# The second merge gate's products of the recurrence stage, moved from the turns to the end of the stage

### Which function is being tuned?

```python
q, k, v, z, a, b, xl, yl, mg = jnp.split(u @ w_in[l], split_at, axis=-1)
...
xc = (seg_dwconv1d(xb, w_conv, n_ctx, LRU_CONV // 2) + b_conv).astype(f32)
...
r = gate(w_rg, b_rg)          # sigmoid of a block-diagonal product, per direction
i = gate(w_ig, b_ig)
log_a = -LRU_C * r * jax.nn.softplus(-lam.astype(f32))[:, None, None]
a = jnp.exp(log_a)
inp = jnp.sqrt(-jnp.expm1(2.0 * log_a)) * (i * xd)
_, h = lax.associative_scan(lambda e, l: (e[0] * l[0], l[0] * e[1] + l[1]), (a, inp), axis=2)
h = from_dirs(h, n_ctx)
return (h * jax.nn.gelu(yb.astype(f32))).astype(out_dtype)
...
g_dn, g_lru = jnp.split(jax.nn.sigmoid(mg + b_merge[l]), N_BRANCH, axis=-1)
```

### What was edited?

The second merge gate (kind 3) leaves the turns. Its eight jobs come last in the order of the jobs, and turn 8 (`m == KT`) multiplies them, one behind the last tile's first gate, two behind its second, one behind its third and four behind its fourth. A turn then has 6 groups instead of 7. ScalarE's copies and evictions and VectorE's subtractions for these eight jobs move to turn 8 too.

```diff
@@ -900,11 +900,13 @@
         g_out = [sem(f"l_g_out{i}") for i in range(2)]
         block = ctx.enter_context(nc.Block())
 
-        JOBS = [(kind, m) for m in range(KT) for kind in range(4)]
+        PER_M = 3
+        JOBS = [(kind, m) for m in range(KT) for kind in range(PER_M)] + [(PER_M, m) for m in range(KT)]
+        TAIL = PER_M * KT
         BLOCK_OF = (BLK_XL, BLK_YL, BLK_MG, BLK_MG + KT)
         GROUPS_OF = (GROUPS, [(OWN_TOK, OWN)], [(OWN_TOK, OWN)], [(OWN_TOK, OWN)])
-        FIRST_GROUP, PER_TURN = (0, 4, 5, 6), 7
-        group_no = lambda kind, m, g=0: m * PER_TURN + FIRST_GROUP[kind] + g
+        FIRST_GROUP, PER_TURN = (0, 4, 5), 6
+        group_no = lambda kind, m, g=0: KT * PER_TURN + m if kind == PER_M else m * PER_TURN + FIRST_GROUP[kind] + g
         products_of = lambda n: group_no(*JOBS[n], len(GROUPS_OF[JOBS[n][0]]) - 1) + 1 if n >= 0 else 0
         GATE_COLS = ((0, 512), (512, 512), (1024, W - 1024))
         COLS = len(GATE_COLS)
@@ -927,7 +929,7 @@
                             e.dma_start(dst, src).then_inc(mask_in, 16)
                 if n == 2:
                     e.wait_ge(zero, 1)
-                if kind == 3:
+                if kind == PER_M - 1:
 
                     wait(e, gate_ps, GATES * (m - 1))
                     for b in range(2):
@@ -969,11 +971,14 @@
             for m in range(KT + 1):
                 for g in range(4):
                     if m < KT:
-                        dense(4 * m, g)
+                        dense(PER_M * m, g)
                     if m:
                         gate(m - 1, g)
+                    if m == KT:
+                        for i in ((0,), (1, 2), (3,), (4, 5, 6, 7))[g]:
+                            dense(TAIL + i, 0)
                 if m < KT:
-                    for n in range(4 * m + 1, 4 * m + 4):
+                    for n in range(PER_M * m + 1, PER_M * m + PER_M):
                         dense(n, 0)
 
         @block.vector
@@ -1055,23 +1060,31 @@
             e.memset(mask[:], 0.0).then_inc(mask_ok, 1)
             low_weight(e, w, 0)
             for m in range(TURNS):
+                if m == KT:
+                    low_weight(e, w, TAIL + 1)
+                    low_weight(e, w, TAIL + 2)
                 if m >= 2:
                     scans(m - 2)
-                for i in range(3):
+                for i in range(2):
                     if m < KT:
-                        low_weight(e, w, 4 * m + 1 + i)
-                    if i < 2 and 1 <= m <= KT:
+                        low_weight(e, w, PER_M * m + 1 + i)
+                    if m == KT:
+                        low_weight(e, w, TAIL + 3 + i)
+                    if 1 <= m <= KT:
                         if m == 1:
                             e.wait_ge(mask_in, 64)
                         keep_direction(m - 1, i)
                 if m < KT:
                     convolve(m)
-                if 4 * m + 4 < len(JOBS):
-                    low_weight(e, w, 4 * m + 4)
+                    low_weight(e, w, PER_M * m + PER_M)
                 if 1 <= m <= KT:
                     for d in range(2):
                         input_square(m - 1, d)
                         gated_input(m - 1, d)
+                        if m == KT and TAIL + 5 + d < len(JOBS):
+                            low_weight(e, w, TAIL + 5 + d)
+                if m == KT:
+                    low_weight(e, w, TAIL + 7)
 
         @block.scalar
         def _(e):
@@ -1143,26 +1156,44 @@
 
             high(0)
             for m in range(TURNS):
+                if m == KT:
+                    high(TAIL + 1)
+                    high(TAIL + 2)
                 for g in range(4):
                     if m < KT:
                         evacuate(0, m, g)
                     if 1 <= m <= KT:
                         gate(m - 1, g)
-                    if g < 3 and m < KT:
-                        high(4 * m + 1 + g)
+                    if g < 2 and m < KT:
+                        high(PER_M * m + 1 + g)
+                    if m == KT:
+                        if g:
+                            evacuate(3, g - 1)
+                        if g < 2:
+                            high(TAIL + 3 + g)
                     if g == 2 and m >= 2:
                         store(m - 2)
-                if 4 * m + 4 < len(JOBS):
-                    high(4 * m + 4)
+                if m < KT:
+                    high(PER_M * m + PER_M)
+                if m == KT:
+                    evacuate(3, 3)
+                    high(TAIL + 5)
                 if 1 <= m <= KT:
                     decays(m - 1)
                 if m < KT:
                     evacuate(1, m)
+                if m == KT:
+                    evacuate(3, 4)
+                    high(TAIL + 6)
+                    evacuate(3, 5)
+                    high(TAIL + 7)
                 if 1 <= m <= KT:
                     roots(m - 1)
                 if m < KT:
                     evacuate(2, m)
-                    evacuate(3, m)
+                if m == KT:
+                    evacuate(3, 6)
+                    evacuate(3, 7)
             for b in range(2):
                 e.wait_ge(y_out[b], 16 * KT // 2)
                 e.wait_ge(g_out[b], 16 * KT)
```

### What does the profiler show before the change?

The page is one execution under the profiler, slowest core; times in us unless marked ns, Lnnn a source line. Parts: engine busy times, 40 slices in busy tenths (PEclk is TensorE's granted clock), DMA queues, the critical chain, the costliest instruction groups (busy, mean ns, idle before and its releaser), DMA issues. The chain is left out here.

```text
span 1827.6 us, 26659 instructions; the slowest of 8 cores (1798.3 to 1827.6 us)
## 1 busy us (share of the span) xinstructions
PE 1576.5 (86%) x10286; PEld 1386.0 (76%) x10286; DVE 1046.6 (57%) x1898; ACT 906.9 (50%) x1491; POOL 353.4 (19%) x385
## 2 busy tenths in 40 slices
PE   6976999999969999932989989888988759799997
PEld 3353999999868888821878878888888759588886
DVE  0743455655445988872456556656656546666564
ACT  4310455555546888871455555565555434622222
POOL 0100000000000000001557456556555300000000
PEclk9977999999979999965899999999999969788889
DMA  7661323331142222205121030020000076166663
GB/s 242 229 218 62 121 96 124 110 124 62 49 138 75 85 83 64 61 9 173 38 85 16 10 116 18 10 103 26 15 13 7 1 242 208 47 205 231 219 231 106
DMA packets 69901, 186.01 MB, mean 102 GB/s; under 512 B 12384, under 2 KB 35040, under 8 KB 66576
## 3 DMA queue, kind: packets, MB, share of 16 engines
q1 hardware_dynamic: 59408, 158.05, 27.0%
q10 hardware_dynamic: 10368, 26.25, 3.9%
HBM read 162.69 MB, written 21.58 MB: 101 GB/s over the span
## 5 line engine op out<-in xcount | busy, mean ns | idle before, releaser
L1383 POOL TENSOR_TENSOR d_am<-d_at,d_level 128x512 fp32r<-128x512 f32 (+1 forms) x224 | 256.5, 1162 | 580.7 <-DVE d_at L1616 415.5
L1631 DVE TENSOR_TENSOR d_tt<-d_tt,d_ps_x 128x512 fp32r<-128x512 f32 (+1 forms) x192 | 123.6, 650 | 166.4 <-PE d_ps_x L1484 165.4
L612 PE MATMUL p_ps_d<-u_hi,p_w_hi 128*128 128x396 f32 (+3 forms) x640 | 199.5, 312 | 8.6 <-DVE p_w_lo L522 8.6
L612 PE MATMUL p_ps_d<-u_hi,p_w_lo 128*128 128x396 f32 (+3 forms) x640 | 197.8, 309 | 0.0
L612 PE MATMUL p_ps_d<-u_lo,p_w_hi 128*128 128x396 f32 (+3 forms) x640 | 197.1, 308 | 0.0
L1808 ACT ACTIVATE d_ut<-d_ps_u 128x512 fp32r<-128x512 f32 (+1 forms) x192 | 107.4, 571 | 176.2 <-PE d_ps_u L1489 170.2
L1803 ACT ACTIVATE d_xs<-d_ps_x 128x512 fp32r<-128x512 f32 (+1 forms) x224 | 124.6, 573 | 91.3 <-PE d_ps_x L1475 71.6
L1484 PE MATMUL d_ps_x<-d_xs,d_ut 128*128 128x256 f32 x720 | 121.9, 293 | 38.5 <-ACT d_xs L1803 36.9
L955 PE MATMUL l_ps_d<-u_hi,l_w_hi 128*128 128x256 f32 (+3 forms) x448 | 143.9, 321 | 12.7 <-DVE l_w_lo L522 12.7
L1484 PEld LDWEIGHTS d_ps_x<-d_xs,d_ut 128*128 128x128 f32 x720 | 99.7, 195 | 52.6 <-ACT d_xs L1803 52.0
L955 PE MATMUL l_ps_d<-u_hi,l_w_lo 128*128 128x256 f32 (+3 forms) x448 | 138.0, 308 | 0.0
(11 more groups left out here) (323 smaller groups left out, 3730.3 us busy)
## 6 DMA issues: line engine op xcount, KB each, us to landing
m_raw<-in_w_up SPq DMA_DIRECT2D x64, 512.0 KB, 4.3
p_raw<-in_w_in SPq DMA_DIRECT2D x32, 512.0 KB, 3.6
l_raw<-in_w_in SPq DMA_DIRECT2D x32, 512.0 KB, 3.9
m_raw<-in_w_down SPq DMA_DIRECT2D x32, 512.0 KB, 5.6
a_ada_w<-in_w_ada SPq DMA_DIRECT2D x14, 1024.0 KB, 7.6
m_raw<-in_w_merge SPq DMA_DIRECT2D x24, 512.0 KB, 13.0
g_ada_w<-in_w_ada SPq DMA_DIRECT2D x10, 1024.0 KB, 9.0
d_rbt<-decay_scratch SPq DMA_DIRECT2D x60, 128.0 KB, 4.0
```

Of the source, the lines that this page charges most:

```text
L612: mm = e.matmul(ps_d[no % 3][:, 0:width], wt[:, slot, k, :], u[:, k, c0:c0 + width], start=(i == 0), stop=(i == 3 * KT - 1))
L1383: e.tensor_tensor(by_two(am[half][:, l % 2], n), by_two(at[half], n), spread(level_mask[:, s:s + n // 2, l, :]), ALU.mult).then_inc(am_ok[ ...
L1631: e.tensor_tensor(tt[half][:, 0:n], tt[half][:, 0:n].bitcast(F32), of4(ps_x[half])[:, 0:n], ALU.add).then_inc(tt_ok[half], 1)
```

### How fast was the old version?

| what | value |
|---|---|
| median of the runs | 1827.16 us |
| profiled execution, its own time | 1829.42 us |
| its span (slowest core; all cores) | 1827.6 us (1798.3 to 1827.6) |
| busy in the span: TensorE, VectorE, ScalarE, GpSimd | 86%, 57%, 50%, 19% |
| first and last dense product of the stage start at | 523.4 us, 781.2 us |
| TensorE, VectorE, ScalarE busy in 600 to 650 us | 50.00, 43.96, 42.99 us |
| the same in 791 to 800 us | 7.51, 8.68, 5.85 us |
| the same in 800 to 810 us | 0.78, 3.49, 9.73 us |
| the same in 810 to 820 us | 0.00, 9.05, 4.65 us |
| granted clock in 600 to 650, and in 791 to 800 us | 0.93, 0.66 |

### What did the forecast say?

It took ScalarE to share the turns' limit with TensorE, and ScalarE and VectorE to be the end's chain. The end grows by 22 us, the turns give 10: +12 us, 1839 us, range 1827 to 1851.

### Did it help?

Change in run time: +1.1%.

| | before | after |
|---|---|---|
| median | 1831.07 us | 1848.39 us |
| ratio of the runs, 95% interval | | 1.0109 (1.0085 to 1.0134) |
| profiled execution, its own time | 1829.42 us | 1846.51 us |
| its span | 1827.6 us | 1844.7 us |

The kernel became 1.1% slower, 20 us by the ratio (15.5 to 24.5). The medians are over all runs (10 and 11), while the ratio leaves out those (2 and 3) in which the cores of one die were at a lower clock and the time some 4% longer. The forecast was slightly slower, +12 us. Its direction held and its size didn't.

A forecast was written before the change was run, and what follows sets the result against it.

The forecast's parts named there:

- ScalarE shares the limit of the turns: Settled turns: TensorE waits for ScalarE's eviction of the first gate, so a product less per turn doesn't give the product back.
- a TensorE limit: Turns: TensorE limits every turn, 8 x 3.1 = 25 us leave, the end gives back 20: 1822 us; no separate chance given.
- The turns give 3.1 us in the first and 0.93 us (an eviction and its wait) in each of the seven others: Turns: first gives its product's wait and eviction, others ScalarE's eviction and wait, 0.47 + 0.46; 9.6 us, say 10.
- The end grows by 22 us: End of the stage: moved copies, evictions and subtractions lengthen the ScalarE and VectorE chain by 22 us.
- third gate: Last tile: two subtractions of about 1.2 us each delay tile 6's scans, moving ScalarE's third gate by 6.7 us.
- fourth: Last tile, behind the third gate: the fourth gate's products wait for a subtraction and a product, about +4 us.
- to the decays: Before the last tile's decays: two evictions (0.93 each), a wait for a store between them and a copy, about +4.5 us.
- decays to roots: Last tile: a table load (1.28), two evictions, two copies and a wait for a product, about +6.5 us.
- One moved product hides in TensorE's wait: End of the stage: TensorE waited 7.8 us for ScalarE there, which hides one moved product.
- the turns' term: All eight turns: 3.1 + 7 x 0.93 = 9.6 us, say 10, set against the end's growth.

### Why was the prediction right in direction and too small?

The main cause of the slower kernel is that the moved copies, subtractions and evictions stand in the order of ScalarE and VectorE between the steps of the last tile, where each engine waits for another. The end of the stage grew from 39.0 to 64.1 us (medians of eight cores). With the moved products cut to an eighth and all else in place it still took 59.4; with the products alone, no copies, subtractions or evictions, 46.9, against 38.7 with nothing moved to it. The turns gave back only 2.2 us. That is +22.6 us in the stage, and the kernel took 1.0109 of its time, 20 us more; the forecast was +12.

- **ScalarE shares the limit of the turns, so a product less isn't a product's time.** Right. With the moved jobs gone altogether the turns fell by 4.7 us in all and the kernel took 0.9992 (0.9960 to 1.0023) of its time, where a TensorE limit would have given some 24 us.
- **The turns give 3.1 us in the first and 0.93 us (an eviction and its wait) in each of the seven others, 9.6 in all.** This is the step that failed: they gave 2.2 us. The largest part of the miss is the clock. Of 40 settled turns (five on each core) the shortest did fall by 0.93, from 32.7 to 31.8 us. But 24 stayed above, 22 of them at 33.3 to 33.4, so that the five together gave 1.4 us on a core (165.2 to 163.7, medians) and not 4.7. TensorE, with a product less, came early to the last tile's second gate and waited 2.0 to 2.5 us for ScalarE, and where the granted clock then fell to 0.50, the 1.2 GHz level, the products behind ran slow just where ScalarE waits for them. Before, the waits there were at most 0.6 us, and no turn had the 0.50. With 14 matmuls put into that wait all 40 turns took 31.8 us, and all turns together fell by another 6.3 us: the clock is the cause. The Trainium skill, TensorE: Matmul & The Clock Gate, section "What's actually happening", tells of a gate that halves the array's clock when it has been idle; by that rule, the trace agrees in the 22 turns (1.00 to 0.50 behind the wait), and in 16 others the clock stayed at 1.00.
- **The rest of that step.** The first turn gave 1.7 us (24.4 to 22.7) and not 3.1, because the product taken out had covered VectorE's subtraction for the next tile: without it TensorE waited 1.1 to 1.4 us for the subtraction on every core, and before on none.

```profile
541.24 0.49 PE L957 MATMUL l_ps_d<-u_hi,l_w_hi 128*128 128x396 f32 x1 [1.35 <-DVE l_w_lo L522]
```

The last turn gave nothing. Before, it had no copy for a next tile and took 31.8 us already; now the copy of the first moved job stands in the eviction's place. With the moved jobs gone altogether it took 30.8 us at best. The seventh eviction stands behind this turn, in the end.
- **What the forecast left out: the level between.** Before, 24 of the 40 turns took 32.7 to 32.8 us, six 32.9 to 33.2, and ten, all on the cores of one die, 33.7 to 34.0. The ten follow stretches in which the granted clock was 0.81 (on the slowest core from 711 to 723 us, ahead of a turn of 33.72), and there TensorE came to the second gate without any wait. With a product less it can be in time even then (0.81 from 611 to 622 us on core 3, in a turn of 31.79); where 0.81 lasted through the gates, a turn took 32.4. So the change took one cost of the clock away and brought another. The same page of the Trainium skill, section "Seeing it yourself", has 13/16 of the clock as a current limit once three cores of a die run dense products; the rows' 0.81 is that value, and no run here tries fewer cores.
- **The end grows by 22 us.** Nearly right: 25.1, and on the slowest core 25.4. The pieces were forecast as 6.7, 4, 4.5 and 6.5 and measured there as 6.8 (third gate), 5.8 (fourth), 5.7 (to the decays) and 7.4 (decays to roots). The first is right. The fourth gate is over because the product ahead of it ran behind a wait of 2.20 us, at 0.51 at first, and took 4.5 us and not 3, which is 1.5 of the 1.8 us; the decays, because the wait for the store of the single buffer, which the forecast's 4.5 leaves about 1.6 us for, took 3.16; the roots, because the eviction ahead of them waited 2.07 us (about 1.2 in the forecast) for a product that began at 0.50.
- **One moved product hides in TensorE's wait.** Right: the first ran from 770.3 to 773.4 us, and TensorE then still waited 9.7 us for ScalarE.

Had the turns given 9.6 us, the stage would have grown by 25.1 - 9.6 = 15.5 us instead of 22.6; of the 10.6 us by which the stage missed the forecast's 12, the turns' term carries 7.1, about two thirds.

### What carries over to other kernels?

Work that is moved out of a loop to "the end" lands in the order of every engine that touches it, and not only in the idle time of the one that it relieves: walk the chain of the last item engine by engine, and see what stands between two of its steps. Where two engines share a loop, relieving one turns its time into a wait, so price the relief by the engine that stays; and if the relieved one is TensorE, see in the trace whether its clock falls behind that wait. Before leaving a wait there, look for work that can stand in it: 14 useless matmuls made the long turns here shorter by 1.5 us. This is shown for the turns only: the whole kernel with them took 1.0127 of the time before (1.0092 to 1.0161), in an execution in which two cores came to the stage some 18 us late.

### What did the runs show of the hardware?

- A wait of TensorE of 2.5 us can end either way: on core 0, behind one of 2.52 us that ended at 623.48, the clock went to 0.69 and 0.50 and the turn took 33.3 us; a turn later, behind one of 2.52 us that ended at 656.80, it stayed at 1.00 and the turn took 31.8. It fell in 22 of the 40 turns.
- An eviction into a single buffer that is stored each time could follow the one before only after 3.6 us (804.72 to 808.36 us), of which 3.16 were the wait for the store of a 128x256 tile.
